# The backward SSD pass with a written order on TensorE, output weights in two tiles, and x1 prefetched

**Trace summary.** One profiled execution on the slowest core, in us unless ns is written; L12 is line 12 of the kernel. 1 busy time (PEld: TensorE's weight loads), 2 busy tenths in 40 slices (PEclk: granted clock), 3 DMA queues, 4 the chain that ended last, 5 costly groups with the idle time before them and its releaser, 6 DMA issues.

```text
span 2242.8 us, 33082 instructions; the slowest of 8 cores (2165.8 to 2242.8 us)
## 1 busy us (share of the span) xinstructions
PE 1720.0 (77%) x10355; PEld 843.5 (38%) x10355; DVE 1350.7 (60%) x2384; ACT 1036.2 (46%) x1748; POOL 459.2 (20%) x553
## 2 busy tenths in 40 slices
PE   0698987987977645997987999999717888878553
PEld 0443434434433222443443444444303444444211
DVE  4347648478565435786776778888653444444475
ACT  4454644654635422654654555555513333333353
POOL 0111110111100100001020120201124454443452
PEclk9987877888988777998999999999858999999886
DMA  9559787668795796669899999943137587588596
GB/s 245 147 163 185 140 176 173 135 198 183 204 155 126 172 189 193 158 157 112 142 152 122 139 150 158 174 113 101 43 100 263 179 299 267 161 307 304 173 333 255
DMA packets 188972, 400.50 MB, mean 179 GB/s; under 512 B 76518, under 2 KB 88939, under 8 KB 183426
## 3 DMA queue, kind: packets, MB, share of 16 engines
q0 software_dynamic: 58528, 189.31, 39.9%
q1 hardware_dynamic: 121058, 183.91, 29.2%
q10 hardware_dynamic: 9216, 25.17, 4.6%
HBM read 452.37 MB, written 166.77 MB: 276 GB/s over the span
## 4 chain that ended last, share of the span: by engine, by line
PE 52%; DMA 13%; DVE 12%; issue 11%; ACT 5%; SPq 3%; another core or an unknown queue 2%; DVEq 1%; POOL 0%; ACTq 0%; POOLq 0%
PE PS L1297 9%; PE PS L1173 9%; PE PS L758 6%; PE PS L1576 6%; PE PS L865 4%; PE PS L1186 3%; DMA wt<-wc_s,IDXW 3%; PE PS L1602 3%; DMA xin<-x 3%; PE PS L916 2%; PE PS L917 2%; DMA B_s<-Bt 2%; PE PS L1675 2%; SPq L1140 1%
## 5 line engine op out<-in xcount | busy, mean ns | idle before, releaser
L1173 PE MATMUL PS<-wz,hTc 128*128 128x512 bf16 x1536 | 367.8, 382 | 11.5 <-issue 8.9
L1297 PE MATMUL PS<-wout,yT 128*128 128x512 bf16 x1024 | 237.2, 386 | 23.6 <-DVE yT L1289 11.9
L1173 PEld LDWEIGHTS PS<-wz,hTc 128*128 128x128 bf16 x1536 | 146.3, 98 | 175.1 <-issue 19.1
L1576 PE MATMUL PS<-wt,hsT 128*128 128x512 bf16 x760 | 186.2, 389 | 16.6 <-DMA wt<-wc_s,IDXW 15.7
L758 PE MATMUL PS<-hT,winx 128*128 128x512 bf16 x768 | 188.5, 412 | 4.6 <-DVE hT L739 4.6
L916 PE MATMUL PS<-RR,gT 128*128 128x512 bf16 x256 | 112.1, 438 | 69.4 <-DMA RR<-cs_s 27.8
L1606 DVE TENSOR_TENSOR yst<-PS,gate_bc 128x1024 bf16<-128x1024 f32 x95 | 116.1, 1224 | 64.1 <-PE PS L1602 42.7
L1297 PEld LDWEIGHTS PS<-wout,yT 128*128 128x128 bf16 x1024 | 98.6, 99 | 134.5 <-issue 31.9
L1568 ACT ACTIVATE hsT<-PS 128x1024 bf16<-128x1024 bf16 x95 | 97.3, 1024 | 94.9 <-PE PS L1186 80.1
L1391 POOL DMA_INDIRECT tok_s<-c2t,idx_all x64 | 73.5, 1149 | 274.9 <-issue 124.2
L1602 PE MATMUL PS<-wt,aT 128*128 128x512 bf16 x380 | 99.7, 386 | 36.8 <-DVE aT L1592 32.8
(11 more groups left out here) (303 smaller groups left out, 3383.1 us busy)
## 6 DMA issues: line engine op xcount, KB each, us to landing
wc_s<-w13p POOLq DMA_DIRECT2D x64, 512.0 KB, 12.9
ys_s<-yst SPq DMA_DIRECT2D x95, 256.0 KB
xin<-w_ada POOLq DMA_DIRECT2D x32, 512.0 KB, 7.5
y_s<-yt SPq DMA_DIRECT2D x32, 512.0 KB, 29.4
wc_s<-w2p POOLq DMA_DIRECT2D x32, 512.0 KB, 12.9
xr<-x SPq DMA_DIRECT2D x32, 512.0 KB
yv<-y_s SPq DMA_DIRECT2D x32, 512.0 KB
x_s<-xr ACTq DMA_DIRECT2D x32, 512.0 KB
```

What stands on the lines that cost most here:

```text
L1173: e.matmul(v.ap(n, 1), lhsT=hT_[:, k, :], rhs=wz[:, k, c0:c0 + 512], start=(k == 0), stop=False)
L1297: ins = e.matmul(vo.ap(n, 1), lhsT=yt_[:, kc, :], rhs=wout3[:, kc, n * 512:(n + 1) * 512], start=(kc == 0), stop=(kc == 15))
L1576: ins = e.matmul(v.ap(), lhsT=h_[:, k, :], rhs=w_[:, k * 512:(k + 1) * 512], start=(k == 0), stop=(k == 7))
```

**Old kernel.**

| | us |
|---|---|
| time, median of 3 runs | 2225.41 (2220.56 to 2237.44) |
| the profiled execution | 2244.39 |
| its span on the slowest core (7) | 2242.8 |
| spans of the eight cores | 2165.8 to 2242.8 |
| PE busy in the span | 1720.0 (77%) |
| DVE busy | 1350.7 (60%) |
| ACT busy | 1036.2 (46%) |
| mean granted TensorE clock, cores | 0.892 to 0.922 |

**Reference program.**

```python
h = rmsnorm(x, norm1_g) * (1.0 + scale1) + shift1
zg, z, xbc, dt_raw = split(h @ w_in + b_in)
y_a = gmlp_mixer(zg, ...)                 # 128x128 position mixing in each chunk
# ssd_mixer:
xbc = silu(depthwise_conv(xbc, conv_w) + conv_b)        # width 5
xs, bm, cm = split(xbc)
y_f = ssd_chunked(xs, dt_f, a_f, bm, cm)
y_b = flip(ssd_chunked(flip(xs), flip(dt_b), a_b, flip(bm), flip(cm)))
y = (y_f + y_b + d_skip * xs) * silu(z)                 # then a gated RMSNorm: y_b of the mix
x = x + gate1 * (concat[y_a, y_ssd] @ w_out)
h = rmsnorm(x, norm2_g) * (1.0 + scale2) + shift2
x = x + gate2 * hier_moe(h)               # top-1 of 4 groups, top-2 of 8 experts, SwiGLU
out = rmsnorm(x, final_g)

def ssd_chunked(x, dt, a, bm, cm):        # chunks of 128 tokens
    a_cs = cumsum(dt * a)
    y_diag = (cm bm^T) * exp(segment sums) @ (x * dt)
    states = bm^T (x * dt * exp(a_cs[-1] - a_cs))
    carry  = carry * exp(a_cs[-1]) + states            # from chunk to chunk
    y_off  = cm @ carry * exp(a_cs)
    return y_diag + y_off
```

**Change tried.** Three things are changed. (1) In the backward pass `front` and `proj` run one tile further ahead, and the order of TensorE is written down in full: the transposes of tile t-2 stand between quarters of the convolution of tile t, and the twelve projections of tile t-2 are dealt out three to each chunk of tile t, between the decay matmuls (`R`), the product with the carry (`mo`), the new state (`mS`) and the output (`my`) of the chunk before. `dt_tile(t-1)` starts ahead of the convolution's matmuls instead of behind the first chunk. (2) The bf16 output weights of the forward pass lie in two SBUF tiles (11 and 5 blocks) instead of one, and the load of B for chunk 0 stands ahead of the load of block 11. (3) In the last stage the chunks of x1 beyond the 18 that have buffers of their own are loaded into the experts' weight buffers, each as soon as the last expert tile that used the buffer is done, instead of when one of the 18 is free again; and at the start of the experts the load of the second weight tile stands behind the list of tokens and the first gathers.

```diff
+        P1["dtm", t] = op("pe", mm, ...)        # and so on: each PE op of the pass gets a name
...
     front(NT - 1)
     proj(NT - 1)
     dt_tile(NT - 1)
+    front(NT - 2)
+    proj(NT - 2)
     for t in range(NT - 1, -1, -1):
+        conv(t)
         if t > 0:
-            front(t - 1)
-            proj(t - 1)
-        conv(t)
+            dt_tile(t - 1)
+        if t > 1:
+            front(t - 2)
+            proj(t - 2)
...
             wjob(P.ops[-1])
-            if c4 == CPT - 1 and t > 0:
-                dt_tile(t - 1)
-    for t in range(NT - 1, 0, -1):
-        P.line([P1["pr", t, 9], P1["tr", t - 1, 0]])
+
+    JO = [8, 9, 10, 11, 0, 1, 2, 3, 4, 5, 6, 7]
+    seq = [("pr", NT - 1, 9), ("tr", NT - 2, 0), ("tr", NT - 2, 1), ("tr", NT - 2, 2), ("tr", NT - 2, 3)] + [("pr", NT - 2, j) for j in range(12)]
+    A = lambda c: [("ms", c), ("tb", c), ("tx", c)]
+    R = lambda c, q: [("R", c, q, 0), ("R", c, q, 1)]
+    for t in range(NT - 1, -1, -1):
+        J = [("pr", t - 2, j) for j in range(12)] if t > 1 else []
+
+        def pj():
+            return [J.pop(0)] if J else []
+        c = t * CPT + 3
+        seq += [("dtm", t - 1)]
+        for k in range(4):
+            seq += [("cv", t, j) for j in JO[3 * k:3 * k + 3]] + ([("my", c + 1)] if k == 0 else []) + [("tr", t - 2, k)]
+        seq += A(c)
+        for c4 in range(3, -1, -1):
+            c = t * CPT + c4
+            seq += R(c, 0) + R(c, 1) + ([("my", c + 1)] if c4 < 3 else [("dtc", t - 1)]) + ([("dts", t - 1)] if c4 == 1 else [])
+            seq += R(c, 2) + [("mo", c)] + pj() + [("mS", c)] + R(c, 3) + ([("dtg", t - 1)] if c4 == 1 else []) + pj()
+            seq += (A(c - 1) if c4 > 0 else []) + pj()
+    seq += [("my", 0)]
+    P.line([P1.get(k) for k in seq])
...
-    wout3 = P.sbuf("wout3", [128, 16, D], BF16)
+    woutA = P.sbuf("woutA", [128, 11, D], BF16)
+    wout3 = P.sbuf("wout3", [128, 5, D], BF16)
...
+    P.line([Q["bb", 0], WL[11]])
...
-    P.line([TL_["w", 0], TL_["w", 1], lstop, TL_["h", 0], TL_["h", 1], TL_["w", 2], TL_["h", 2], TL_["w", 3], TL_["h", 3], TL_["w", 4], TL_["h", 4]])
+    P.line([TL_["w", 0], lstop, TL_["h", 0], TL_["h", 1], TL_["w", 1], TL_["h", 2], TL_["w", 2], TL_["h", 3], TL_["w", 3], TL_["h", 4], TL_["w", 4]])
...
+    XC = [(xc[c][:], xc[c]) for c in range(NB)]
+    XC += [(wt[j // 3][:].bitcast(F32)[:, (j % 3) * D:(j % 3 + 1) * D], ("xw", j)) for j in range(NCH - NB)]
+
     def xload(c):
-        x_ = xc[c % NB]
-        dma("sp", lambda e, x_=x_, c=c: e.dma_start(out=x_[:], in_=x1_d[c * 128:(c + 1) * 128, :]), ("xc", c % NB), reads=[("x1", c)],
-            writes=[x_], nbytes=1 << 19, after=[P.ops[-1]] if c < NB else [])
+        x_, xk = XC[c]
+        if c < NB:
+            aft = [P.ops[-1]]
+        else:
+            s_ = (c - NB) // 3
+            aft = [TL_["y", max(i for i in range(NTL) if i % NSTR == s_)]]
+        dma("sp", lambda e, x_=x_, c=c: e.dma_start(out=x_, in_=x1_d[c * 128:(c + 1) * 128, :]), ("xc", c), reads=[("x1", c)],
+            writes=[xk], nbytes=1 << 19, after=aft)
...
+    for c in range(NB, NCH):
+        xload(c)
     YSD = [("ysd", i) for i in range(NTL)]
     for q in range(NCH // 4):
         s_ = sc[q % 2]
         for c in range(4 * q, 4 * q + 4):
-            y_, x_ = yg[c % 4], xc[c % NB]
-            if c >= NB:
-                xload(c)
+            y_, (x_, xk) = yg[c % 4], XC[c]
```

More of the change, by code:

```diff
@@ L786, in mm @@
             return ins
-        op("pe", mm, reads=HK + WK, writes=[v], dur=tpe(1024, 32))
+        P1["dtm", t] = op("pe", mm, reads=HK + WK, writes=[v], dur=tpe(1024, 32))
         b4 = lambda ap: bcm(ap, [128, CPT, 32])
@@ L805, in mmc @@
             return e.matmul(v2.ap()[:, 128:256], lhsT=ones_f, rhs=da, start=True, stop=True)
-        op("pe", mmc, reads=[K[3], cf], writes=[v2], dur=1.6)
+        P1["dtc", t] = op("pe", mmc, reads=[K[3], cf], writes=[v2], dur=1.0)
         op("dve", lambda e: e.tensor_scalar(out=m_, in0=dt_, scalar1=1e-19, scalar2=None, op0=ALU.max), reads=[K[0]], writes=[K[1]], dur=0.24)
@@ L837, in trc @@
             return ins
-        op("pe", trc, reads=[(sp, 0), (sp, 1), (sp, 2), cbf], writes=[v3_], dur=0.3)
+        P1["dts", t] = op("pe", trc, reads=[(sp, 0), (sp, 1), (sp, 2), cbf], writes=[v3_], dur=0.3)
         ct = csT[0]
@@ L850, in trg @@
             return ins
-        op("pe", trg, reads=[(gp, 0), (gp, 1), (gp, 2), cbf], writes=[v4], dur=0.6)
+        P1["dtg", t] = op("pe", trg, reads=[(gp, 0), (gp, 1), (gp, 2), cbf], writes=[v4], dur=0.6)
         gt_ = gT[t % 2]
@@ L866, in mm @@
                 return ins
-            op("pe", mm, reads=[(dgall, j), (pre, j), (pre, "L"), (pre, "R")], writes=[v], dur=tpe(2560, 5))
+            P1["cv", t, j] = op("pe", mm, reads=[(dgall, j), (pre, j), (pre, "L"), (pre, "R")], writes=[v], dur=tpe(2560, 5))
             op("act", lambda e, v=v, j=j: e.activation(out=pre[:, j, 2:2 + TL], in_=v.ap(), func=AF.Silu,
@@ L885, in trx @@
             return ins
-        op("pe", trx, reads=[(pre, j) for j in range(8)] + [cbf], writes=[v], dur=tpe(1024, 8))
+        P1["tx", c] = op("pe", trx, reads=[(pre, j) for j in range(8)] + [cbf], writes=[v], dur=tpe(1024, 8))
         op("dve", lambda e: e.tensor_copy(out=xs_[:].rearrange("p h d -> p (h d)"), in_=v.ap().bitcast(BF16)), writes=[v, xs_], dur=0.69)
@@ L894, in trb @@
             return ins
-        op("pe", trb, reads=[(pre, 8), (pre, 9), cbf], writes=[v2], dur=tpe(256, 2))
+        P1["tb", c] = op("pe", trb, reads=[(pre, 8), (pre, 9), cbf], writes=[v2], dur=tpe(256, 2))
         op("dve", lambda e: e.tensor_copy(out=B_[:], in_=v2.ap().bitcast(BF16)[:, 0:256]), writes=[v2, B_], dur=0.3)
@@ L907, in mms @@
             return ins
-        op("pe", mms, reads=[(pre, j) for j in range(8, 12)], writes=[vs], dur=tpe(256, 2))
+        P1["ms", c] = op("pe", mms, reads=[(pre, j) for j in range(8, 12)], writes=[vs], dur=tpe(256, 2))
         op("act", lambda e: e.activation(out=scT[:].rearrange("p g l -> p (g l)"), in_=vs.ap()[:, 0:256], func=AF.Copy),
@@ L917, in mmr @@
                     return e.matmul(vr.ap(), lhsT=ident_bf, rhs=mk, start=False, stop=True)
-                op("pe", mmr, reads=[(gt_, "g"), (gt_, "one"), (rr, "sel"), (rr, "row"), cbf], writes=[vr], dur=tpe(1024, 2))
+                P1["R", c, q, d] = op("pe", mmr, reads=[(gt_, "g"), (gt_, "one"), (rr, "sel"), (rr, "row"), cbf], writes=[vr], dur=tpe(1024, 2))
                 op("act", lambda e, vr=vr, q=q, Eo=Eo: e.activation(out=Eo[:, q * 4:(q + 1) * 4, :].rearrange("p h l -> p (h l)"),
@@ L941, in mmo @@
                 return ins
-            op("pe", mmo, reads=[(pre, 10), (pre, 11), cb], writes=[vo], dur=tpe(1024, 2))
+            P1["mo", c] = op("pe", mmo, reads=[(pre, 10), (pre, 11), cb], writes=[vo], dur=tpe(1024, 2))
             op("dve", lambda e: e.tensor_tensor(out=ytt[:].rearrange("p (h d) -> p h d", d=64), in0=vo.ap().rearrange("p (h d) -> p h d", d=64),
@@ L954, in mmy @@
             return ins
-        op("pe", mmy, reads=[(pre, j) for j in range(8)] + [Ddiag, xs_, ytt] + [(ef, q) for q in range(4)], writes=[vy], dur=tpe(2048, 24))
+        P1["my", c] = op("pe", mmy, reads=[(pre, j) for j in range(8)] + [Ddiag, xs_, ytt] + [(ef, q) for q in range(4)], writes=[vy], dur=tpe(2048, 24))
         if c < NCH - 1:
@@ L970, in mmS @@
                 return ins
-            op("pe", mmS, reads=[B_, xw], writes=[vS], dur=tpe(1024, 2))
+            P1["mS", c] = op("pe", mmS, reads=[B_, xw], writes=[vS], dur=tpe(1024, 2))
             crf = carry[:].rearrange("p h d -> p (h d)")
@@ L1069, in build_nc @@
     zs = [P.sbuf("zs%d" % i, [128, D], BF16) for i in range(2)]
-    wout3 = P.sbuf("wout3", [128, 16, D], BF16)
+    woutA = P.sbuf("woutA", [128, 11, D], BF16)
+    wout3 = P.sbuf("wout3", [128, 5, D], BF16)
+    wo_of = lambda kc: woutA[:, kc, :] if kc < 11 else wout3[:, kc - 11, :]
+    wo_key = lambda kc: (woutA, kc) if kc < 11 else (wout3, kc)
     e0 = P.sbuf("e0", [128, 128], BF16)
@@ L1105, in build_nc @@
     ebase, iotat, pcol, iot8, iot4 = c2t[:, 0:32], c2t[:, 32:96], c2t[:, 96:97], c2t[:, 97:105], c2t[:, 105:109]
+    Q = {}
     def hload(c):
@@ L1115, in loads @@
             reads=[("xs_d", c)], writes=[xsc[c % 2]], nbytes=1 << 18)
-        dma("sp", lambda e: e.dma_start(out=BCc[c % 2][:, 0, :], in_=B_d[c]), ("Bld", c % 2), reads=[("B_d", c)], writes=[(BCc[c % 2], 0)], nbytes=1 << 16)
-        dma("sp", lambda e: e.dma_start(out=BCc[c % 2][:, 1, :], in_=C_d[c]), ("Cld", c % 2), reads=[("C_d", c)], writes=[(BCc[c % 2], 1)], nbytes=1 << 16)
+        Q["bb", c] = dma("sp", lambda e: e.dma_start(out=BCc[c % 2][:, 0, :], in_=B_d[c]), ("Bld", c % 2), reads=[("B_d", c)], writes=[(BCc[c % 2], 0)], nbytes=1 << 16)
+        Q["bc", c] = dma("sp", lambda e: e.dma_start(out=BCc[c % 2][:, 1, :], in_=C_d[c]), ("Cld", c % 2), reads=[("C_d", c)], writes=[(BCc[c % 2], 1)], nbytes=1 << 16)
     def xrload(c):
@@ L1138, in build_nc @@
```

(32 more changed lines are left out.)

**Predicted.** The prediction took PE to limit some stretches of the backward pass and DVE others, with DMA and ACT close behind. Its terms gave 2225 - 42 - 15 - 8 = 2160 us, range 2100 to 2215.

**Effect.** Faster: a run takes 3.4% less time than it did.

The kernel after takes 2165.73 us (median; 2139.21 to 2236.95) against 2222.98 us for the kernel before (2220.09 to 2237.44). The ratio is 0.9659, 95% interval 0.9583 to 0.9735: faster by about 3.4%, 57 us by the medians and 76 us by the ratio. (A kernel's executions come in a fast and in a slow state, in which cores are granted a lower clock; a ratio compares fast ones alone, the medians take all.) The profiled execution took 2236.95 us. In another execution of the kernel after, of 2139.21 us, the eight spans were 2096.9 to 2137.7 us.

The account below looks back on a forecast made before the run.

Parts of the forecast that it names:

- 42 us for the backward pass: Backward pass: projections placed between the parts of the chunks, where PE idles and DVE works, save 42 us over seven tiles.
- 15 for the change of passes: Change of passes: PE's 41.5 us wait for B shrinks by 15 us with split weights and B ahead of the last five.
- 8 for the last stage: Last 150 us: PE waits 19.2 us for gathers, 29.5 for ACT; moving 14 x1 loads, 7.3 MB, earlier saves 8 us.
- 5 to 7 us a tile for seven tiles: Backward pass: a tile could at best shrink from 90 to 80 us; half is counted, 5 to 7 us for each of seven.
- DVE limits the chunks' stretch and PE the projections: Backward-pass tile: PE busy 25.00 of 25.00 us in projections; DVE 43.28 of 46.00 in four chunks, PE 35.74.
- DMA's 72 us a tile: Backward pass: DMA's 72 us a tile and ACT's exponentials stand close behind, so only half the possible gain is counted.
- The way to the slower side: Backward pass: fixed order makes PE wait, GpSimd's casts fall behind; 1.5 us lost on 32 chunks gives 2270 us; slower 0.07.

**Why the prediction was right.**

The prediction gave 2160 us, 2100 to 2215, and 83% for faster by over 1%. The time is 2165.73 us against 2222.98, ratio 0.9659 (0.9583 to 0.9735). Direction and main cause were right. That the sum came within 6 us is in part luck: it added 42 us for the backward pass, 15 for the change of passes and 8 for the last stage. The first was of the right size, the second brought a few us at most, the third nothing, and a fourth of about 22 us, which the prediction left out, made up for them.

- **Main cause: the backward pass, forecast 42 us.** The change runs the projections one tile further ahead and writes TensorE's order so that they stand between the parts of the chunks. With this part alone the pass takes 658 us (646 to 667 over the cores), where kernels with the old pass, measured beside it, took 702 and 707. Their mean clocks over the pass overlap (0.91 to 0.93 against 0.88 to 0.94), and in the first 540 us, at 0.92 to 0.95 on the cores compared, PE makes 3157 weight loads instead of 2946. In the full kernel the pass takes 669 us, 35 less than the old one. The forecast of 5 to 7 us a tile for seven tiles was of the right size. It was read from a core that was granted 0.77 to 0.81 in that stretch, where the old pass took 732 us; on the core with 0.94 in the first 540 us it took 690.
- **Why it pays.** The prediction said that DVE limits the chunks' stretch and PE the projections, and that mixing them fills PE's idle time. That is half of it. With the distance of two tiles kept and the written order taken out, the pass takes 687 us: 17 to 20 us less than the old one and 18 more than with the order. So about half of the gain is there while PE's order is still the scheduler's. What makes it is argued and not shown: one wait that went is that of decay matmuls for the copy of the next tile's transposed x out of PSUM, 17.2 us before and 1.5 then, but that kernel also starts `dt_tile` earlier, and no run separates the two. The 18 us come from the written order itself; with it PE is 0.95 to 0.97 busy and DVE 0.89 to 0.95 for 45 us of a tile. The prediction put all of it down to the order.
- **It stopped where the prediction said it would.** "DMA's 72 us a tile ... stand close behind": the DMA engines' share over the first 540 us of the pass rose from 0.77 to 0.81 on cores at the same clock, and between two tiles there are now 30 us in which PE is busy 16.0 and DVE 12.8 us, with the DMA engines 0.75 to 0.92 busy. DVE waits 15.9 of these 30 us for stores of output weights that it has scaled, and PE 8.9 us for a boundary copy that stands behind them on DVE.
- **Change of passes, forecast 15 us.** PE waited 41 us for the load of B behind sixteen loads of weights. With the output weights in two tiles and B moved up, as the only edit, that wait falls from 42 to 33 us in the mean of the cores, but PE's waits for the decay rows of the last tiles rise from 19 to 25, the forward pass ends 7 us earlier and the mean span, 2180 us, is that of the kernel before. With the new backward pass the split takes the first wait from 44 to 31 us and the second rises from 26 to 31; the backward pass is 11 us longer (669 against 658) and the forward pass 12 to 25 us shorter (793 against 768 to 781). In whole spans nothing is left of it: the full kernel with the second weight tile loaded early has 2148 us in the mean and the one with the new backward pass alone 2144. The failed step was to take part of a wait behind one queue for time that is free once the queue is changed; the waits for the decay rows took back about half, and where the rest went stays open.
- **Last stage, forecast 8 us.** Zero: with the early loads of x1 as the only edit the ratio is 1.0022 (0.9956 to 1.0088), and the full kernel's mean span is 2119 to 2131 us without them and 2116 to 2133 with them. The last stage proper is 11 us shorter (134 for 145), but the first combining matmul comes 12 us later. The prediction said that 7.3 MB "leave this stretch for the one before"; they went to where the stores of the last expert rows must land before the first gather can be issued. With the 14 loads of 512 KB among those stores, at 401 to 426 GB/s, that gather is issued on core 0 15.4 us after the last expert matmul instead of 4.7. The Trainium skill ("DMA: Bandwidth & Descriptors", Issuing engines are not separate DMA queues) says that transfers started by the sync engine and by GpSimd run on the same 16 DMA engines and interleave. No run here tests that for this wait: the x1 loads and the stores that they hold up are both SyncE's, and GpSimd's gathers start only behind them.
- **Left out: the order of the experts' first loads, about 22 us.** The change also puts the load of the second weight tile behind the list of tokens and the first gathers. With only this put back, the mean span is 2148 us instead of 2126, the gap ahead of the experts 63 us instead of 56 and their stage 396 instead of 383. The list of tokens, 49 KB by its shape of 95x128 words, lands in 4.14 us with one weight tile of 1.5 MB ahead of it and in 15.17 with two. The stage itself is shorter under another order on TensorE, which the list scheduler writes once the loads have changed places. The prediction gave this line no price.
- **The way to the slower side** (PE waiting in a fixed order for 1.5 us a chunk, 2270 us) didn't come. New waits of the fixed order are there, 17.8 us in all for a boundary copy of the convolution on core 0, but they cost less than the old ones.

In mean spans of the cores the account is: 2180 us before, 2144 with the new backward pass (-36), 2148 with the split and the early x1 added (+4, within the scatter), 2126 with the experts' first loads in their new order (-22). That is 54 us; the measured gain of the slowest core lies between 57 and 76 us. The 2144 rests on one execution.

**What to carry to other kernels.**

Where two engines take turns as the limit inside one tile, first look one tile further ahead (that was worth 17 to 20 us here, together with an earlier start of the step sizes and with no order written), then write the mixed order (18 more). A transfer moved earlier is free only if nothing waits for the DMA engines at the place it goes to; look at what is issued right behind it. Small loads that everything waits for, such as lists of indices, belong ahead of large ones that are merely next: one swapped line was worth more here (about 22 us) than the split of the weights and the early loads together. And such a line can change what a list scheduler writes for every tile behind it, so price it by a run.

**What the runs showed of the hardware.**

TensorE's granted clock has a level of 0.81 that neither idle time nor the kernel explains. Core 7 of the kernel after ran its backward pass at it with PE busy 88 of 90 us, in the same execution in which core 0 ran the same instructions at 0.91 to 0.95:

```profile
360.00:450.00 90.00, 88.26 (x550) 44.07 (x548) 67.50 (x107) 54.29 (x91) 11.18 (x22) 0.81 0.78 190
```

It came on pairs of neighbouring cores (6 and 7 in this execution, 2 and 3 in that of the kernel without the written order) while the other pair of the same die stayed at 0.90 or above. The backward pass then took 696 and 713 us instead of 651 to 684, about 36 us more, as much as the whole change gained in it; the experts' stage at 0.81 took 421 us on cores 4 and 5 instead of 380 to 383. The Trainium skill ("TensorE: Matmul & The Clock Gate", Part 1) names a state of 13/16 of 2.4 GHz that a current limit sets for the whole die; the level agrees with 0.81, the whole die doesn't: here it was two of its four cores for hundreds of microseconds.
